# Own tokens' products in plain fp32 with the weight tile stationary, q and gates among the V tiles, heads by pairs

**Trace summary.** The page is one execution under the profiler, slowest core; times in us unless marked ns, Lnnn a source line. Parts: engine busy times, 40 slices in busy tenths (PEclk is TensorE's granted clock), DMA queues, the critical chain, the costliest instruction groups (busy, mean ns, idle before and its releaser), DMA issues.

```text
span 951.6 us, 17216 instructions; the slowest of 8 cores (946.6 to 951.6 us)
## 1 busy us (share of the span) xinstructions
PE 928.8 (98%) x7015; PEld 841.9 (88%) x7015; DVE 610.0 (64%) x859; ACT 478.5 (50%) x753; POOL 82.0 (9%) x98
## 2 busy tenths in 40 slices
PE   7999999999999999998999999999999999999996
PEld 7999999999999999997989999999988766556663
DVE  5654434343444433887886888886575588989986
ACT  5332222222222221666657777774434477788865
POOL 0110011100110011310101111110300000000000
PEclk8999999999999999999999999999999999999999
DMA  8332322233322411446446453342374598899994
GB/s 238 111 96 89 112 89 79 70 119 98 94 70 84 123 56 45 142 134 167 162 115 217 152 171 103 121 116 74 89 156 140 171 318 281 239 332 327 330 328 148
DMA packets 43158, 145.25 MB, mean 153 GB/s; under 512 B 5540, under 2 KB 6324, under 8 KB 43080
## 3 DMA queue, kind: packets, MB, share of 16 engines
q1 hardware_dynamic: 41348, 139.74, 47.8%
q0 software_dynamic: 1488, 4.24, 1.9%
q10 hardware_dynamic: 244, 0.17, 0.1%
HBM read 141.96 MB, written 2.17 MB: 151 GB/s over the span
## 4 chain that ended last, share of the span: by engine, by line
PE 86%; DVE 5%; DMA 4%; ACT 3%; issue 2%; SPq 0%; DVEq 0%; ACTq 0%
PE ps L1556 63%; PE ps L1585 14%; DMA rawx<-w 3%; PE ps L1534 3%; DVE wl L1297 2%; PE ps L1728 2%; ACT wh L987 2%; PE ps L1776 1%; DMA h<-x 1%; PE ps L1805 1%; PE ps L1779 1%; PE ps L1718 0%; PE ps L1737 0%; DVE rs L1327 0%; PE ps L1735 0%
## 5 line engine op out<-in xcount | busy, mean ns | idle before, releaser
L1556 PE MATMUL ps<-xh,wh 128*128 128x264 f32 (+1 forms) x1360 | 281.6, 288 | 4.0 <-DVE xl L1309 4.0
L1297 DVE TENSOR_TENSOR wl<-raw,wh 128x1024 fp32r<-128x1024 f32 (+2 forms) x189 | 231.0, 1231 | 82.9 <-ACT wh L987 81.4
L1556 PE MATMUL ps<-xh,wl 128*128 128x264 f32 (+1 forms) x1360 | 278.0, 286 | 0.0
L1556 PE MATMUL ps<-xl,wh 128*128 128x264 f32 (+1 forms) x1360 | 277.8, 286 | 0.0
L987 ACT ACTIVATE wh<-raw 128x1024 fp32r<-128x1024 f32 (+2 forms) x189 | 188.7, 1006 | 132.8 <-PE ps L1556 108.7
L1556 PEld LDWEIGHTS ps<-xh,wh 128*128 128x128 f32 (+1 forms) x1360 | 213.1, 189 | 6.5 <-DVE xl L1309 4.7
L1556 PEld LDWEIGHTS ps<-xl,wh 128*128 128x128 f32 (+1 forms) x1360 | 211.4, 188 | 0.0
L1556 PEld LDWEIGHTS ps<-xh,wl 128*128 128x128 f32 (+1 forms) x1360 | 211.1, 189 | 0.0
L1297 DVE TENSOR_TENSOR wl<-rawx,wh 128x1024 fp32r<-128x1024 f32 x72 | 86.3, 1220 | 9.1 <-ACT wh L987 8.4
L987 ACT ACTIVATE wh<-rawx 128x1024 fp32r<-128x1024 f32 x72 | 75.0, 1055 | 11.9 <-PE ps L1585 5.7
L1407 DVE SCALAR_TENSOR_TENSOR cvt<-xp,par_s,cvt 128x528 f32<-128x528 f32 (+1 forms) x96 | 63.0, 656 | 22.9 <-ACT cvt L1084 20.7
(11 more groups left out here) (261 smaller groups left out, 1200.6 us busy)
## 6 DMA issues: line engine op xcount, KB each, us to landing
raw<-w SPq DMA_DIRECT2D x157, 512.0 KB, 4.8
rawx<-w SPq DMA_DIRECT2D x72, 512.0 KB, 11.1
raw<-w SPq DMA_DIRECT2D x24, 384.0 KB, 3.1
raw<-w SPq DMA_DIRECT2D x10, 256.0 KB, 2.8
vt<-vadd SPq DMA_DIRECT2D x5, 512.0 KB, 8.5
h<-x SPq DMA_DIRECT2D x3, 528.0 KB, 8.2
kT<-kadd SPq DMA_DIRECT2D x4, 296.0 KB, 6.2
sini_s<-sini POOLq DMA_DIRECT2D x8, 128.0 KB, 4.7
```

The costliest lines, as they stand in the source:

```text
L1297: dve.tensor_tensor(wl[:, t % SLOTS, 0:n], src, wh[:, t % SLOTS, 0:n].bitcast(F32), ALU.subtract).then_inc(rest_dve, 1)
L1556: ins = pe.matmul(bank(pair(i) + a, HALF, mrows), w[:, s, k * P:k * P + mrows], x[:, k, a * HALF:(a + 1) * HALF], start=k == 0 and w is wh ...
```

**Starting point.**

| | us |
|---|---|
| median of 3 runs | 951.38 |
| profiled execution: its own time / span of the slowest core | 953.38 / 951.6 |
| PE busy, whole span | 928.8 (98%) |
| DVE busy | 610.0 (64%) |
| ACT busy | 478.5 (50%) |
| chain that ended last: PE / DVE / DMA | 86% / 5% / 4% |
| V and the tiles among it end at about | 752 |
| heads and the branch tiles among them end at about | 828 |
| HBM read | 141.96 MB |

**Task.**

```python
h = h + 0.5 * swiglu(rmsnorm(h), ffn1_w_in, ffn1_w_out)
u = rmsnorm(h)
z, xbc, dt, q, k, v, f, g_ssm, g_attn = split(u @ w_in)
o_ssm  = ssm_branch(z, causal_conv(xbc), dt)      # 32 heads, 2048 features
o_attn = fox_attend(q, k, v, cumsum(log_sigmoid(f)))   # 16 heads of 64
h = h + (sigmoid(g_ssm) * (o_ssm @ w_br_ssm) + sigmoid(g_attn) * (o_attn @ w_br_attn)) @ w_out
h = h + 0.5 * swiglu(rmsnorm(h), ffn2_w_in, ffn2_w_out)
y = rmsnorm(h)                                     # D = 1024, FF = 2816
```

**Modification.** The tiles of q, both gates, both branches and w_out (56 of 128 x 1024) are no longer split. PE reads the raw slot as the stationary operand, 128 x 128 at a time, against 74 tokens that move, in plain fp32 with one matmul where there were three. The result has features on partitions, so the transposes of q, of the merged branches and of h for FFN 2 fall away. All 24 tiles of q and the gates (12 before) stand among V, four to a V tile. Three raw slots more (`rawy`, `rawz`) open there. The heads go by pairs with 14 of the 16 bs tiles between them; ba and wo come in groups of 4, 3 and 1 output blocks. FFN 2 stays as it was (three products, 74 tokens stationary).

```diff
-OWN_TILES = [(kind, c, i) for kind, c in (("q", 0), ("q", 1), ("ga", 0)) for i in range(KT * WIDE // SLOT)]
-V_AND_OWN = [tile for m in range(KT) for tile in (OWN_TILES[2 * m - 4:2 * m - 2] if m >= 2 else []) + [("V", m, 0)]]
+OWN_TILES = [(kind, m, 0) for kind in ("q", "ga", "gs") for m in range(KT)]
+V_AND_OWN = [tile for m in range(KT) for tile in (OWN_TILES[4 * m - 8:4 * m - 4] if m >= 2 else []) + [("V", m, 0)]]
...
+    for i in range(0, HEADS, 2):
+        one, two = FILLS[i // 2]
+        steps.append(("score", i))
+        steps.extend([("vt", KT - 1)] if i == 0 else [("turn", i - 2)])
+        steps.append(("exp", i))
+        fill_in(one)
+        steps.extend([("score", i + 1), ("scale", i)])
+        if i:
             steps.append(("turn", i - 1))
+        steps.append(("exp", i + 1))
+        fill_in(two, [("scale", i + 1)])
+        if i:
             give(i - 2)
...
-    both(("ba", 0), ("ba", 1), {6: [("mt", 0)]})
-    both(("wo", 0), ("wo", 1), {1: [("mt", 1)], 6: [("tx", 0), ("tsq", 0, 0), ("tpart", 0)]})
-    both(("ffa2", 0), ("ffb2", 0), {1: [("tx", 1), ("tsq", 0, 1), ("trs", 0)]})
+    for g in range(len(ENDING)):
+        unit("ba", g)
+    for g in range(len(ENDING)):
+        unit("wo", g, [("x2", g)])
+    both(("ffa2", 0), ("ffb2", 0), {0: [("nsum",)], 2: [("h1t",)]})
...
+            def features_unit(i, n):
+
+                u = UNITS[i]
+                kind, t = u.kind, u.tiles[n]
+                per = 2 if kind == "bs" else 1
+                w, _ = raw_of(t)
+                out = bank(own_bank(i), OWN, at=n // per * OWN)
+                raw_ready(pe, t)
+                if i == OWN_FIRST and n == 0:
+                    pe.wait_ge(xown_ready, 1)
+                for k in range(KT):
+                    kk = n % per * KT + k
+                    if kind == "ba" and u.n == n == 0 and k % 4 == 0:
+                        pe.wait_ge(o_ready, k // 4 + 1)
+                    if kind == "wo" and u.n == n == 0:
+                        pe.wait_ge(merged, group_of("ba", k) + 1)
+                    ins = pe.matmul(out, w[:, k * P:(k + 1) * P], MOVING[kind][:, kk, :], start=kk == 0, stop=kk == per * KT - 1)
                 ins.then_inc(w_used, 1)
```

More of the change, by code:

```diff
@@ L70 @@
 PARTS = [(0, 6), (6, 6), (12, 6), (18, 4)]
-WIDE = 512
-CHUNKS2 = [(c, min(WIDE, FF - c)) for c in range(0, FF, WIDE)]
-HALVES = D // WIDE
+WIDE, ROW = P, 512
+CHUNKS2 = [(c, min(ROW, FF - c)) for c in range(0, FF, ROW)]
+HALVES = D // ROW
 YROWS = [(0, 64), (64, OWN)]
@@ L103 @@
 COL_OWN, COL_C = 0, 1
-COL_HALF, COL_Q = 2, 3
+FOURS = [range(0, 4), range(4, 8)]
+ENDING = [range(0, 4), range(4, 7), range(7, 8)]
+BLOCKS = {"q": FOURS, "ga": FOURS, "gs": FOURS, "bs": FOURS, "ba": ENDING, "wo": ENDING}
+MOST = 4
+FILLS = [(1, 1)] * 6 + [(1, 0)] * 2
 class Unit:
@@ L137, in add, with add_group @@
         tiles.extend((kind, n, i, nk, width) for i, nk in enumerate(nks))
+    def add_group(kind, g, rows=KT):
+        of = [(m, i) for m in BLOCKS[kind][g] for i in range(rows // KT)]
+        units.append(Unit(kind, g, range(len(tiles), len(tiles) + len(of)), (KT,) * len(of), P, EMPTIED_BY[kind]))
+        tiles.extend((kind, m, i, KT, P) for m, i in of)
     def add_both(*both):
-        per = SLOT // WIDE
+        per = SLOT // ROW
         nks = (per,) * (KT // per)
@@ L145, in add_both @@
         for u, (kind, n) in enumerate(both):
-            units.append(Unit(kind, n, [len(tiles) + at for at, (v, _) in enumerate(order) if v == u], nks, WIDE, EMPTIED_BY[kind]))
-        tiles.extend(both[u] + (i, per, WIDE) for u, i in order)
+            units.append(Unit(kind, n, [len(tiles) + at for at, (v, _) in enumerate(order) if v == u], nks, ROW, EMPTIED_BY[kind]))
+        tiles.extend(both[u] + (i, per, ROW) for u, i in order)
     for p, (f0, nt) in enumerate(PARTS):
@@ L165, in list_units @@
             add("K", 0)
-            add("C", 0, width=WIDE)
+            add("C", 0, width=ROW)
     for m in range(EARLY_K, KT):
         add("K", m)
[L169 to L179, removed]
+    at, base = {}, len(tiles)
+    for t, (kind, m, i) in enumerate(V_AND_OWN):
+        at.setdefault((kind, m if kind == "V" else group_of(kind, m)), []).append(base + t)
+        tiles.append((kind, m, i, KT, P))
+    for (kind, n), of in sorted(at.items(), key=lambda u: ("V", "q", "ga", "gs").index(u[0][0]) * KT + u[0][1]):
+        units.append(Unit(kind, n, of, (KT,) * len(of), P, EMPTIED_BY[kind]))
+    for kind, rows in (("bs", 2 * KT), ("ba", KT), ("wo", KT)):
+        for g in range(len(BLOCKS[kind])):
+            add_group(kind, g, rows)
     add_both(("ffa2", 0), ("ffb2", 0))
@@ L191, with place_tiles @@
 OWN_FIRST = AT["q", 0]
-LATE_FIRST = AT["ga", 1]
+LATE_FIRST = AT["bs", 0]
 TAIL = UNITS[LATE_FIRST].first
-def slot_of(t):
[L198 to L214, removed]
+SPLIT_TILES = [t for t, tile in enumerate(WTILES) if tile[0] not in BLOCKS]
+SPLIT_BELOW = [sum(s < t for s in SPLIT_TILES) for t in range(len(WTILES) + 1)]
+MORE_FROM = min(UNITS[OWN_FIRST].tiles) + 3
+def place_tiles():
+    opens = [0] * RING + [MORE_FROM] * (YRING + ZRING) + [TAIL] * XRING
+    last, uses, out = [-1] * len(opens), [0] * len(opens), []
+    for t in range(len(WTILES)):
+        freed = {s: before - (AHEAD if WTILES[before][0] not in BLOCKS else 0) if before >= 0 else s - len(opens)
+                 for s, before in enumerate(last) if opens[s] <= t}
+        s = min(freed, key=freed.get)
+        uses[s] += 1
+        out.append((s, last[s], uses[s]))
+        last[s] = t
+    return out
+PLACED = place_tiles()
+def slot_of(t):
+    return PLACED[t][0:2]
+USES = [uses for _, _, uses in PLACED]
 def count_emptied():
-    done, out = {"act": 0, "dve": 0}, []
+    done, out = {"act": 0, "dve": 0, "own": 0}, []
     for u in UNITS:
@@ L263, in splits @@
         between = list(between)
-        while low[0] < min(upto, len(WTILES)) - behind:
+        upto = SPLIT_BELOW[min(upto, len(WTILES))]
+        while low[0] < upto - behind:
             if high[0] <= low[0]:
-                steps.append(("hi", high[0]))
+                steps.append(("hi", SPLIT_TILES[high[0]]))
                 high[0] += 1
-            steps.append(("lo", low[0]))
+            steps.append(("lo", SPLIT_TILES[low[0]]))
             low[0] += 1
@@ L389, in make_schedule, with give @@
     last = late.pop()
+    def give(i):
+        steps.append(("give", i))
+        if (i + 2) % (HEADS // HALVES) == 0:
+            steps.append(("ot", (i + 2) // (HEADS // HALVES) - 1))
     after = [[("conv2",) + last, ("S", b - 1), ("Sown", b - 1)], [("Tb", b, 0), ("Tb", b, 1), ("T", b, 0), ("T", b, 1), ("Y", b - 1), ("YT", b - 2)],
@@ L394, in make_schedule @@
         unit("K", m, after[m - EARLY_K])
-    in_v = {0: after[KT - EARLY_K], 4: [("qt", 0)], 6: [("qt", 1)]}
-    for kind, n, j in V_AND_OWN:
+    in_v = {0: after[KT - EARLY_K]}
+    for kind, n, _ in V_AND_OWN:
         if kind == "V":
@@ L399, in make_schedule, with fill_in @@
             continue
-        i = AT[kind, n]
+        blocks = BLOCKS[kind][group_of(kind, n)]
+        i, j = AT[kind, group_of(kind, n)], n - blocks[0]
         splits(UNITS[i].tiles[j] + 1 + AHEAD)
         steps.append(("unit", i, j))
-        if j == len(UNITS[i].nks) - 1:
+        if n == blocks[-1]:
             steps.append(("evac", i))
[L406 to L418, removed]
+    fill = [(g, j) for g in range(len(FOURS)) for j in range(len(UNITS[AT["bs", g]].nks))]
+    def fill_in(n, between=()):
+        for _ in range(n):
+            g, j = fill.pop(0)
+            u = AT["bs", g]
+            splits(UNITS[u].tiles[j] + 1 + AHEAD, 1, between)
+            between = ()
             steps.append(("unit", u, j))
@@ L421, in fill_in @@
                 steps.append(("evac", u))
[L423 to L437, removed]
+        steps.extend(between)
+    for i in range(0, HEADS, 2):
[6 more added lines that the diff above has]
+        if i:
             steps.append(("turn", i - 1))
-        else:
-            fill_in(filled[:1])
+        steps.append(("exp", i + 1))
+        fill_in(two, [("scale", i + 1)])
+        if i:
             give(i - 2)
-            fill_in(filled[1:])
-    both(("ba", 0), ("ba", 1), {6: [("mt", 0)]})
-    both(("wo", 0), ("wo", 1), {1: [("mt", 1)], 6: [("tx", 0), ("tsq", 0, 0), ("tpart", 0)]})
-    both(("ffa2", 0), ("ffb2", 0), {1: [("tx", 1), ("tsq", 0, 1), ("trs", 0)]})
+    steps.append(("turn", HEADS - 2))
+    fill_in(1)
+    steps.append(("turn", HEADS - 1))
+    fill_in(len(fill))
+    give(HEADS - 2)
+    for g in range(len(ENDING)):
[3 more added lines that the diff above has]
+    both(("ffa2", 0), ("ffb2", 0), {0: [("nsum",)], 2: [("h1t",)]})
     for j in range(1, len(CHUNKS2)):
@@ L532, in build_program @@
         with ExitStack() as s:
[L533 to L537, removed]
+            gates = sb("gates", [P, 2 * KT, OWN], F32, s)
+            added = sb("added", [P, 2, MOST, OWN], F32, s)
```

(169 more changed lines are left out.)

311 lines of the change are left out of this document (102 added, 209 removed).

**Predicted.** PE was taken to bound the kernel where the change acts. From 951 us, 21 us more for own tiles and 8 us saved gave 964, less 2 us for heads waiting less on VectorE: 962 us, range 922 to 974.

**After the run.** The kernel now needs 2.5% more time.

The changed kernel takes 974.9 us (median of 4 runs) against 951.58 us for the kernel before beside it: ratio 1.0249, 95% interval 1.0229 to 1.0269. Some executions ran in a slower second state, such as the one of 1018.2 us of the kernel before, and the ratios leave them out. The profiled execution took 976.41 us, its slowest core 974.6 us.

The account below looks back on a forecast made before the run.

Parts of the forecast that it names:

- the price of an own tile on PE: Own tiles on PE: 16 loads of about 110 ns make 1.76 us a tile against 1.38, so 56 tiles cost 21 us more.
- The savings: Transposes of q, merged and h, waits, and PE idle around ba and wo: 8 us; heads waiting less on VectorE: 2 us.
- the claim that the extra slots keep DMA from ending last: DMA queue, full from 820 us: moving 12 gate tiles among V and the extra slots keep it from ending last.
- within 2%: Whole kernel: time within 2% of the kernel before, chance 0.57.
- The rival: Own tiles on PE: loads hide behind the moving stream, 1.06 us a tile, kernel 924 us; faster by over 2% given 0.27.

**Why the prediction was wrong.**

The forecast was 962 us, no change over 2%; measured were 974.9 us and a ratio of 1.0249 (1.0229 to 1.0269). Where the 23 us between the two traces (951.6 to 974.6 us) came from:

| term | us | from |
|---|---|---|
| 56 own tiles at 1.775 in place of 1.38 us | +22.1 | 64 records in 7.10 us; 12 matmuls in 2.75 us |
| PE without work for the first weight tile behind V | +1.6 | PE's timeline; the DMA piece of the chain is 4.84 us, but PE had the first head's work in it |
| half clock behind it | +9.8 | nine pieces of the chain against the same at full clock (6.30 for 3.57, 2.18 for 1.16 us, ...) |
| V starts earlier | -3.9 | 691.51 to 687.66 us |
| FFN 2's steady part | -3.1 | 88.5 to 85.4 us; the chain's DMA waits of 15.44 and 17.86 us gone |
| transposes and short waits between | -3.5 | the rest |

The starts of V and of the steady part in the chain of the kernel before; in the changed one they are 687.66 and 889.22 us:

```profile
691.51 3.65 PE ps L1556 x30
...
863.09 11.07 PE ps L1585 x48
```

The main cause is the price of an own tile on PE. Plain fp32 with 128 columns of weight stationary issues 16 records with a load each, and a load of 128 columns takes longer (111 ns) than 74 tokens need to pass. This step was forecast rightly, from records that took 65 to 66 ns with 74 stationary columns and loads that grew by 0.86 ns a column, at 1.76 us a tile, and measured at 1.775. Three runs show the cause: with half of the tokens moving a tile still took 1.76 us at full clock; with 128 columns moving 64 records took 7.14 us for 7.10; with only 64 columns of weight loaded in 12 of 16 records, a q or gate tile fell to 1.50 us and the kernel to 954.0 us, about 15 us less than with full loads and the same slot order. The Trainium skill, "TensorE: Matmul & The Clock Gate", section "LDWEIGHTS (loading the stationary operand)", puts a load at its columns over 1.2 in ns, so 107 ns for 128. The records came 111 ns apart, within 4% of that; the profile gives a single such load 192 ns from its start to its end. The section "Weight-path perf modes — Fast Weight Load (FWL) and DoubleRow" of that page says that the fast load isn't used for fp32, which fits loads that cost this much.

The savings were put at 10 us, 8 for the transposes and the waits around ba and wo and 2 for the heads; by the table they are 10.5. That this came out so near is partly luck: 3.9 us of it are V's earlier start and 3.1 us FFN 2's steady part, neither of which was a term of the sum, and 3.5 us are left for what was to give 10. No run shows why V starts earlier. Own tiles and savings alone give 951.6 + 22.1 - 10.5 = 963.2 us, and the four cores that kept their clock behind V did end at 963 to 964 us. The other 11.4 us of the slowest core are the wait and the clock.

The step that failed is the claim that the extra slots keep DMA from ending last. The number of slots was read and their order was not. The new placement gave the first eight tiles behind V to slots that can't be filled before V is done, so the queue stood still for 22.8 us with seven other slots coming free. The first tile then landed 3.6 to 7.3 us after the queue went on; PE had the first head's work in that time and stood still for the tile for 0.4 to 2.0 us, 1.6 on the slowest core. A second and larger price was nowhere in the sum: behind the wait the granted clock fell to its lower level on the four cores on which PE stood still longest (1.6 to 2.0 us), and that cost 9.8 us on the slowest. Handing the slots out as they come free removed the wait and this fall on every core and brought the ratio from 1.0249 to 1.0143 (1.0075 to 1.0211): about 10 us less by the ratios, 5 by the medians (974.9 and 969.76 us). The same slot order put into the kernel before left its PE without work for 7.6 us on the slowest core, brought the clock there to 0.50, and gave a ratio of 1.0144 (1.0091 to 1.0197) by itself. Without it the forecast "within 2%" would likely have stood, at 14 us above before by the ratio, or 16 by the medians, rather than 10; the interval reaches just past 2%.

The rival, that loads hide behind the stream so that a tile takes 1.06 us and the kernel 924 us, had no part in it: a tile took 1.775 us.

What stays open: with the slots handed out as they come free, seven of eight cores lost clock at the start of FFN 2 (3.2 us on the slowest, in three pieces: 1.63, 5.24 and 1.24 us for 1.23, 2.82 and 0.89), behind 27 us of own products and some short waits; the kernel before has waits of PE there that are nearly as long (1.3 us at most, against 1.4) and no such fall. Moving 128 columns in place of 74 did not stop it on five of eight cores, so a thin stream alone isn't the reason, and with most loads cut to 64 columns seven of eight cores lost clock there too, though PE stood still for 2.3 us and not 1.4. The cause isn't shown.

**What to carry to other kernels.**

With few tokens, a product with the weight stationary costs its loads: compare the load of its stationary columns, times the number of records, with the stream of the other orientation, before counting the splits and transposes that fall away on engines that don't end last. When buffers are given out by a rule, list the first tiles behind each stage with the moment in which their slot opens; one slot that opens late holds up every transfer queued behind it. Price a wait of PE with the clock behind it as well: here the half clock cost 9.8 us behind a wait in which PE stood still for 1.6 us.

**What the runs showed of the hardware.**

The granted clock can fall without any wait. With 37 of 74 tokens moving in most products and the loads unchanged, PE had no wait from 680 us on and the clock was down to 0.55 from 698 to 700 us, in the first 64 records of that kind; from 880 to 900 us PE and PEld were both busy for 20.00 of 20 us and the clock stood at 0.50; the kernel took 1033.95 us where with 74 tokens it took 969.76. The Trainium skill, "TensorE: Matmul & The Clock Gate", section 'Part 1: The HAM clock gate (the "warmup" mystery)', says that the clock follows how busy the array has been; the busy share that a trace shows is not that measure, as this run shows.

How long PE stands still does not settle it alone. In the changed kernel all four cores on which PE stood still for the late tile for 1.6 to 2.0 us lost clock; with 128 columns moving ahead of the same wait, two of four cores with 1.7 to 2.2 us kept it at 1.00, in one profiled execution of each.

Plain fp32 records of 64 stationary columns took 75 to 88 ns when some full ones stood among them, against 65 to 66 ns for rows of 74 columns alone; the runs do not tell why.
